# Attention's probabilities and values in high and low parts, and half of the output projection's operand made ahead of the last merge

### What does this kernel compute?

```
proj = rms_norm(x) @ w_in
qa, ka, va, za, aa, ba, qb, kb, vb = split(proj)
o_a = gdn_mixer(qa, ka, va, za, aa, ba, ...)   # gated delta net, 4 heads x 128
o_b = dilated_mixer(qb, kb, vb)                # 8 heads x 64, three dilated windows, merged
x = x + rms_norm(concat[o_a, o_b] @ w_out)

# in each window of dilated_mixer, per head:
s = where(valid, q k^T / 8 + alibi, -inf)
e = exp(s - max(s)); l = sum(e)
o = (e @ v) / l
```

### What was edited?

In attention the values and the transposed probabilities are now kept as two rounded parts. The values are stored with both parts side by side (128 columns per head instead of 64) and loaded per head instead of per pair of heads. `pv` now does, for each block of 128 keys, one rounded matmul of the high probabilities with both parts of the values (128 columns), and one of the low probabilities with the high values (64 columns); before it was one matmul of 64 columns without rounding. ScalarE's copy gives the high part, and a new VectorE instruction, `pt_low`, gives the low part, behind `smax` and `fin` in the same tick; the next transposes and `pv` wait for it. There is one buffer for the transposed probabilities instead of two. `fin` now adds the two sums. The values' tiles come out of PSUM through ScalarE (high) and VectorE (low). Delta net's half of the output projection's operand (`conv` 0) is made ahead of the last merge, and the output projection waits for each half on its own, at its first and its third granule.

```diff
@@ -58,7 +58,7 @@
 GDN_PARTS = [("c", 12, 1, "a"), ("c", 1, 1, "a")]
 Z_PARTS = [("c", GH, 1, "a")]
 QK_PARTS = [("c", 6, 1, "d")]
-KV_PARTS = [("c", 2, 1, "d"), ("r", 4, TT, "adad")]
+KV_PARTS = [("c", 2, 1, "d"), ("r", 4, TT, "dddd")]
 ROW_PARTS = [("r", 4, TT, "adad")] * 2
@@ -165,13 +165,16 @@
     t += [("load", k, 0) for k in range(6 + 2 * h)]
     for u in range(-2, UNITS + 1):
         t.append(("att", u, 0))
+        if h == 0 and u == UNITS:
+            t.append(("conv", 0, 0))
         if h == 0 and u % 8 == 0 and u > 0:
             t.append(("pair", u // 8 - 1, 0))
         if h and u >= 12 and u % 8 in (4, 5, 6):
             t += [("merge", (u - 12) // 8, k) for k in ((0,), (1,), (2, 3))[u % 8 - 4]]
     if h:
-        t += [("idle", 0, 0)] * 3 + [("merge", 3, 0), ("merge", 3, 1), ("idle", 0, 0), ("merge", 3, 2), ("merge", 3, 3)]
-    t += [("conv", k, 0) for k in range(2)]
+        t += [("conv", 0, 0)] + [("idle", 0, 0)] * 2
+        t += [("merge", 3, 0), ("merge", 3, 1), ("idle", 0, 0), ("merge", 3, 2), ("merge", 3, 3)]
+    t += [("conv", 1, 0)]
     return t
@@ -458,11 +463,12 @@
             both_orders = arena_r[:, 10:12, :] if hd % 2 else cT_r[:, 2:4, :]
             return both_orders.rearrange("p b (r c) -> p b r c", r=TT)
-        def v_ring(h, p):
+
+        def v_ring(h, hd):
             if h == 0:
-                return cT[:, 7 + 4 * (p % 2), :].rearrange("p (c d) -> p c d", d=P)
-            return flat(cT[:, 6 + 4 * (p % 2):8 + 4 * (p % 2), :]).rearrange("p (c d) -> p c d", d=P)
+                return cT_r[:, 7 + 4 * (hd % 2), :].rearrange("p (c d) -> p c d", d=2 * AD)
+            return flat(cT_r[:, 6 + 4 * (hd % 2):8 + 4 * (hd % 2), :]).rearrange("p (c d) -> p c d", d=2 * AD)
         def bias_of(hd):
             return arena[:, hd % 2, :]
@@ -470,23 +476,24 @@
         def prob_of(n):
             return arena[:, 4 + n % 2, :]
-        def pt_of(n):
-            return arena[:, 8 + n % 2, :]
+
+        pt_hi, pt_lo = arena_r[:, 8, :], arena_r[:, 9, :]
         def onat_of(p):
             return flat(arena[:, 12 + 2 * (p % 2):14 + 2 * (p % 2), :]).rearrange("p (a i d) -> p a i d", a=2, i=TT)
-        def vs_ring(p):
-
-            return flat(arena[:, 2 + 4 * (p % 2):4 + 4 * (p % 2), :]).rearrange("p (a r d) -> p a r d", a=2, r=TT)
+        def vs_ring(hd):
+
+            return flat(arena_r[:, 2 + 4 * (hd % 2):4 + 4 * (hd % 2), :]).rearrange("p (a r d) -> p a r d", a=2, r=TT)
         def strided(v):
             return v.rearrange("p (c r) -> p r c", r=TT)
         def out_cols(n, a=0):
-            return slice(256 * (n % 2) + a * AD, 256 * (n % 2) + (a + 1) * AD)
+
+            return slice(256 * (n % 2) + 2 * a * AD, 256 * (n % 2) + 2 * (a + 1) * AD)
         def km_of(h, hd):
             return km_all[:, 2 * hd:2 * hd + 2, :] if h else km_ring[:, hd % 2, :, :]
@@ -727,12 +731,13 @@
                 na, nd = EVC[QKV_TURN[h][n]]
                 pool.wait_ge(acc_act, na)
                 pool.wait_ge(acc_dve, nd)
-                if n >= 8:
-                    pool.dma_start(v_dram[h][n - 8], v_slot(h, n - 8)).then_inc(slot_stored[n - 8], 16)
-                    return
                 for part in range(2):
-                    dst = (q_dram if n < 4 else k_dram)[h][part][n % 4]
-                    pool.dma_start(dst, qk_slot(h, n, part)).then_inc(slot_stored[2 * (n % 2) + part], 16)
+                    src = qk_slot(h, n, part)
+                    if n >= 8:
+                        dst, src = v_dram[h][n - 8][:, :, part, :], src.rearrange("p (h d) -> p h d", h=AH)
+                    else:
+                        dst = (q_dram if n < 4 else k_dram)[h][part][n % 4]
+                    pool.dma_start(dst, src).then_inc(slot_stored[2 * (n % 2) + part], 16)
             def vm_load(h, hd):
@@ -777,15 +782,16 @@
                         rows = slice(a * AD, (a + 1) * AD)
                         pool.dma_start(queries(h, hd, b)[rows, :], q_dram[h][(a + b) % 2][p][ch, :]).then_inc(s, 16)
-            def v_load(h, p):
-                s = attn["v_in0"] if p % 2 == 0 else attn["v_in1"]
+            def v_load(h, hd):
+
+                s = attn["v_in0"] if hd % 2 == 0 else attn["v_in1"]
                 for hh in range(h + 1):
                     first = TT - 1 if h and hh == 0 else 0
-                    pool.dma_start(v_ring(h, p)[:, hh * TT + first - (TT - 1) * h:(hh + 1) * TT - (TT - 1) * h, :],
-                                   v_dram[hh][first:, :, p * P:(p + 1) * P].rearrange("i p d -> p i d")).then_inc(s, 16)
+                    pool.dma_start(v_ring(h, hd)[:, hh * TT + first - (TT - 1) * h:(hh + 1) * TT - (TT - 1) * h, :],
+                                   v_dram[hh][first:, :, hd].rearrange("i p a d -> p i (a d)")).then_inc(s, 16)
                     if h:
-                        rows = v_dram[hh].rearrange("i p d -> (i p) d").rearrange("(c r) d -> c r d", r=TT)
-                        pool.dma_start(vs_ring(p)[:, hh, :, :], rows[:, :, p * P:(p + 1) * P]).then_inc(s, 16)
+                        rows = v_dram[hh].rearrange("i p h a d -> (i p) h (a d)").rearrange("(c r) h d -> c r h d", r=TT)
+                        pool.dma_start(vs_ring(hd)[:, hh, :, :], rows[:, :, hd, :]).then_inc(s, 16)
             def bias_load(h, hd):
                 s = attn["bias_in0"] if hd % 2 == 0 else attn["bias_in1"]
@@ -868,9 +874,9 @@
                         u = l
                         if h and u > 0 and u % 8 == 7:
                             exchange(u // 8, False)
-                        if u in (9, 17):
+                        if u > 4 and u % 4 == 1 and u // 4 + 1 < AH:
                             pool.wait_ge(attn["out_psum"], h * UNITS + u - 1)
-                            v_load(h, u // 8 + 1)
+                            v_load(h, u // 4 + 1)
                         if u >= 0 and u % 4 == 2 and u // 4 + 2 < AH:
                             pool.wait_ge(attn["scores"], h * UNITS + u + 2)
                             qk_load(h, u // 4 + 2)
@@ -1082,6 +1089,8 @@
                     pe.wait_ge(w_lo_ok, i + 1)
                     if act0 is not None:
                         pe.wait_ge(act_lo_ok, act0 + 2 * j + 2)
+                    if mix0 is not None and j in (0, 2):
+                        pe.wait_ge(delta["mix_lo"], mix0 + 1 + j // 2)
                     for tt in range(tiles):
                         if j == 0:
                             bank_free(BANK[i] + tt)
@@ -1316,21 +1325,21 @@
                 def pv(u):
                     hd, i = u // TT, u % TT
                     n = h * UNITS + u
-                    p = hd // 2
-                    ch = slice((hd % 2) * AD, (hd % 2 + 1) * AD)
                     if u >= 1:
                         pe.wait_ge(attn["out_sbuf"], n)
                     pe.wait_ge(attn["pT_sbuf"], n + 1)
-                    if u % 8 == 0:
-                        pe.wait_ge(attn["v_in0"] if p % 2 == 0 else attn["v_in1"], 32 * h + (64 if h else 16) * (p // 2 + 1))
+                    if i == 0:
+                        pe.wait_ge(attn["v_in0"] if hd % 2 == 0 else attn["v_in1"], 64 * h + (64 if h else 16) * (hd // 2 + 1))
                     if h == 0:
-                        groups = [[v_ring(h, p)[:, c, ch] for c in range(i + 1)]]
+                        groups = [[v_ring(h, hd)[:, c, :] for c in range(i + 1)]]
                     else:
-                        groups = [[v_ring(h, p)[:, i + c, ch] for c in range(2)], [vs_ring(p)[:, c, i, ch] for c in range(2)]]
+                        groups = [[v_ring(h, hd)[:, i + c, :] for c in range(2)], [vs_ring(hd)[:, c, i, :] for c in range(2)]]
                     for a, values in enumerate(groups):
+                        out = SB[3][:, out_cols(n, a)]
                         for c, v in enumerate(values):
-                            mm = pe.matmul(SB[3][:, out_cols(n, a)], pt_of(n)[:, (2 * a + c) * P:(2 * a + c + 1) * P], v,
-                                           start=(c == 0), stop=(c == len(values) - 1))
+                            keys = slice((2 * a + c) * P, (2 * a + c + 1) * P)
+                            pe.matmul(out, pt_hi[:, keys], v, start=(c == 0), stop=False)
+                            mm = pe.matmul(out[:, 0:AD], pt_lo[:, keys], v[:, 0:AD], start=False, stop=(c == len(values) - 1))
                     mm.then_inc(attn["out_psum"], 1)
                 for what, l, k in MIXER[h]:
@@ -1462,10 +1471,9 @@
             ffn(0, ha, 1, 3, 2)
             ffn(0, ha, 3, 4, 3, 3)
             finish()
-            pe.wait_ge(delta["mix_lo"], 2)
             job[0] = norm(1, 4)
             for _ in range(2):
-                rgroup(hb, 4, TT, 2)
+                rgroup(hb, 4, TT, 2, mix0=0)
             finish()
             ready(4)
             job[0] = norm(2, 5)
@@ -1491,9 +1499,8 @@
             job[0] = mix_job
             ffn(1, ha, 0, 2, 3, 3)
             finish()
-            pe.wait_ge(delta["mix_lo"], 4)
             for _ in range(2):
```

(56 more changed lines are left out.)

### What does the profiler show before the change?

How to read it: one execution, slowest core, us unless ns; L and a number is a source line. 1 busy time by engine, 2 the same in 40 slices (tenths; PEclk the granted TensorE clock), 3 DMA queues, 4 the chain that set the end, 5 groups by cost and what they waited for, 6 DMA issues and landing times.

```text
span 2452.7 us, 31975 instructions
## 1 busy us (share of the span) xinstructions
PE 2419.0 (99%) x12800; PEld 2005.9 (82%) x12800; DVE 1239.4 (51%) x2012; ACT 962.9 (39%) x1503; POOL 442.5 (18%) x605
## 2 busy tenths in 40 slices
PE   8999999999999999999999999999999999999997
PEld 7888888888888888888888877888788888888886
DVE  6353334673555534468845475445453536433334
ACT  6332223432333224645434343487253434322222
POOL 1442000201222221122112242332020012100001
PEclk9999999999999999999999999999999999999998
DMA  7644333535322235344344341664343244533331
GB/s 218 195 153 130 95 95 98 161 92 166 95 61 69 70 103 145 114 166 127 87 119 140 93 127 60 166 144 103 123 130 110 86 146 163 172 95 103 95 95 69
DMA packets 333522, 293.04 MB, mean 119 GB/s; under 512 B 14528, under 2 KB 272832, under 8 KB 332864
## 3 DMA queue, kind: packets, MB, share of 16 engines
q1 hardware_dynamic: 297856, 204.56, 28.1%
q0 software_dynamic: 34336, 86.18, 11.6%
q10 hardware_dynamic: 1184, 0.27, 0.1%
HBM read 257.34 MB, written 33.62 MB: 119 GB/s over the span
## 4 chain that ended last, share of the span: by engine, by line
PE 96%; DVE 1%; ACT 1%; issue 1%; POOL 0%; DMA 0%; SPq 0%; DVEq 0%; ACTq 0%; POOLq 0%
PE acc L1066 18%; PE acc L1068 18%; PE acc L1067 18%; PE acc L1092 10%; PE acc L1094 10%; PE acc L1093 10%; PE side L1332 2%; PE side L1147 1%; PE side L1390 1%; PE side L1256 1%; PE side L1313 1%; PE side L1227 1%; PE side L1239 1%; PE side L1293 0%; PE side L1160 0%
## 5 line engine op out<-in xcount | busy, mean ns | idle before, releaser
L2051 DVE TENSOR_TENSOR w_lo<-w_raw,w_hi 128x1024 fp32r<-128x1024 f32 x384 | 474.1, 1235 | 526.1 <-ACT w_hi L1569 524.3
L1569 ACT ACTIVATE w_hi<-w_raw 128x1024 fp32r<-128x1024 f32 x384 | 405.8, 1057 | 557.4 <-PE acc L1094 314.6
L1066 PE MATMUL acc<-ha_hi,w_hi 128*128 128x512 f32 (+1 forms) x960 | 380.8, 397 | 0.0
L1066 PE MATMUL acc<-hb_hi,w_hi 128*128 128x512 f32 x960 | 373.6, 389 | 0.0
L1068 PE MATMUL acc<-hb_hi,w_lo 128*128 128x512 f32 x960 | 373.5, 389 | 0.0
L1067 PE MATMUL acc<-hb_lo,w_hi 128*128 128x512 f32 x960 | 373.4, 389 | 0.0
L1068 PE MATMUL acc<-ha_hi,w_lo 128*128 128x512 f32 (+1 forms) x960 | 368.6, 384 | 0.0
L1067 PE MATMUL acc<-ha_lo,w_hi 128*128 128x512 f32 (+1 forms) x960 | 367.7, 383 | 0.0
L1092 PE MATMUL acc<-w_hi,act_hi 128*128 128x512 f32 x688 | 273.8, 398 | 0.0
L1094 PE MATMUL acc<-w_lo,act_hi 128*128 128x512 f32 x688 | 268.4, 390 | 0.0
L1093 PE MATMUL acc<-w_hi,act_lo 128*128 128x512 f32 x688 | 268.1, 390 | 0.0
(11 more groups left out here) (405 smaller groups left out, 3378.3 us busy)
## 6 DMA issues: line engine op xcount, KB each, us to landing
w_raw<-in_ffn_w_gate SPq DMA_DIRECT2D x88, 512.0 KB, 3.7
w_raw<-in_ffn_w_up SPq DMA_DIRECT2D x88, 512.0 KB, 3.7
w_raw<-in_ffn_w_down SPq DMA_DIRECT2D x88, 512.0 KB, 3.4
w_raw<-in_w_in SPq DMA_DIRECT2D x56, 512.0 KB, 3.8
x_dram<-xbuf POOLq DMA_DIRECT2D x24, 512.0 KB, 3.0
xbuf<-x_dram POOLq DMA_DIRECT2D x24, 512.0 KB, 6.2
w_raw<-in_w_out SPq DMA_DIRECT2D x16, 512.0 KB, 3.5
w_raw<-in_mem_wq SPq DMA_DIRECT2D x16, 512.0 KB, 4.0
```

What stands on the lines that cost most here:

```text
L1066: pe.matmul(out, hi[:, k, 0:m], xh[:, k, 0:n], start=(k == 0), stop=False)
L1569: act.activation(w_hi[:, j % RING, :], w_raw[:, j % RING, :], ACT.Copy).then_inc(w_hi_ok, 1)
L2051: dve.tensor_tensor(w_lo[:, j % RING, :], w_raw[:, j % RING, :], w_hi[:, j % RING, :].bitcast(F32), ALU.subtract).then_inc(w_lo_ok, 1)
```

### How long did it take before?

| | |
|---|---|
| time, median of 3 runs | 2456.7 us (2456.24 to 2456.84) |
| profiled execution, its own time | 2454.38 us, span 2452.7 us |
| granted TensorE clock, mean | 0.997 of full speed |
| busy: TensorE / VectorE / ScalarE / GpSimd | 2419.0 / 1239.4 / 962.9 / 442.5 us |
| chain that ended last, share of TensorE | 96% |
| values matmuls (L1332): share of that chain; records | 2%; 416 |
| transposes of the probabilities (L1313): records, 800 to 1760 us | 208 |
| TensorE's longest waits: norm (L1147) / `conv`'s low part (L2499) / transposes (L1313) on the copy | 10.0 / 2.2 / 1.3 us, once each |
| VectorE, 128x512 product out of PSUM (L2125), mean | 688 ns |

### Did it help?

Slower: a run takes 0.79% more time than it did.

The kernel became slower: 2476.1 us (median of 4 runs, 2473.69 to 2476.26) against 2456.5 us (2454.5 to 2456.84), a ratio of 1.0079 with a 95% interval of 1.0062 to 1.0097. That is 19.6 us more; the forecast was 2472 us, slower.

The account below looks back on a forecast made before the run. TensorE was taken to bound the kernel (2419.0 us busy of 2452.7). Stalls of 10 and 8 us, minus 2 for the earlier `conv`, about 0 for the matmuls: 16 us slower, 2472 us, range 2455 to 2492.

Parts of the forecast that it names:

- this wait and its place: Next transposes on TensorE need `pt_low`, which VectorE runs after `smax` and `fin`: 0.3 to 0.5 us of stall a tick.
- The size of one stall: TensorE ahead of the next transposes: 0.75 us after six large matmuls, 0.1 after nine, none after twelve.
- a wider `fin`: VectorE, ahead of `pt_low`: a wider `fin` adds perhaps 0.1 us to the 1.36 us chain from the scores.
- The sum of the stalls: Transposes: 10 us over about 24 second-half units, 8 us over 32 first-half units at some 0.25 us each.
- a risk: VectorE's weight splits in the same queue can add to the first half's stall; no size given.
- The matmuls: Values matmuls on TensorE: eight rounded ones per unit take as much as before; nothing counted, 4 us either way.
- The earlier `conv`: Making `conv` earlier gives back at most the 2.2 us wait; counted as 2 us less.
- The rival of the prediction: VectorE far enough ahead for no stalls, 64-column rounded matmuls 0.07 us apart: 12 us less, 2442 us; faster 0.14.

### Why was the prediction right, term by term?

**The main cause.** TensorE waits for the low part of the probabilities. VectorE made it at the end of its tick, behind the maxima (`smax`) that can start only when the tick's scores are there, and behind the output's sum (`fin`), and the transposes of the next unit need it. TensorE, on which nearly the whole kernel depends, stood 21.9 us ahead of those transposes, 2.1 us before the change. With the low part moved ahead of the maxima, and nothing else changed, the kernel took 2463.1 us instead of 2476.1; with the low part left out it took 2457.2 us. The prediction named this wait and its place. The two profiled executions differ by 21.9 us (2476.3 and 2454.4): the waits grew by 19.7 us, the half clock behind the longest of them cost 2.6 us, about 2.8 us came back around the output projection, and 2.4 us are spread over small terms.

**The size of one stall.** It was put at 0.75 us when six large matmuls lie between two ticks, 0.1 us for nine and none for twelve. In the second half the trace of the changed kernel has 0.81 to 0.87 us in four of the nine ticks behind six matmuls (the others less), 0.13 to 0.39 us in ticks behind nine where VectorE was late, and none behind twelve or more. The sum that gave it needed only the kernel before: 1.36 us from the scores to the end of `fin`, 0.1 for a wider `fin` and 0.69 us for a 128x512 product out of PSUM, against 1.39 us of large matmuls. The wider `fin` cost 0.14 us more (0.42 instead of 0.28), not 0.1.

**The sum of the stalls.** 18 us were forecast, 10 in the second half and 8 in the first; they grew by 9.7 us in the first half and 10.0 in the second. The total was right partly by luck: 6.7 us of the 21.9 came from six ticks in which ScalarE's copy was late behind a table load and the exponentials of the next unit, which the prediction had not seen, one of them 2.7 us long. Waits in which VectorE was late, the only ones forecast, come to 15.2 us, 8.4 in the first half and 6.8 in the second. In the first half they were not spread as forecast: 0.25 us in each of 32 units was put down, but the first twelve, all but one of them behind twelve large matmuls, did not wait at all, and sixteen of the other twenty waited 0.65 us on average; in four of these (3.0 us) a weight split of 1.2 us stood ahead of `pt_low` on VectorE, which the prediction had named as a risk. The step that fell short is that it looked only at VectorE: the low part has two engines ahead of it, and the one that comes last counts. The half clock behind the longest wait was in no term of the sum.

A page of the Trainium skill bears on that wait: "ScalarE: Activation LUTs", section "What ACT_TABLE_LOAD costs", gives about 1283 ns for the load, and the trace agrees with 1.28 us. It adds a drain of about 1380 ns for every switch; here the load starts 0.02 us behind the activation before it and the next activation starts 1.29 us behind the start of the load, so the trace shows no such drain on either side, and the measurement decides.

**The matmuls.** Nothing was counted for them, 4 us either way, because the loading of 128 weight columns, not the columns streamed, sets the distance. That held. For the values, loads of weights start 0.11 us apart in both kernels, for matmuls of 128 and of 64 columns alike. With the low part moved forward, so that hardly a wait disturbs the ticks, transposes, values and scores of all 64 units took 0.5 us longer than before. The values matmuls themselves start 0.15 and 0.08 us apart in turn, 0.11 on average, against 0.10 before; and the first of them follows the transposes 0.06 us sooner (0.38 us for four transposes instead of 0.44), which gives most of it back.

The Trainium skill, page "TensorE: Matmul & The Clock Gate", section "LDWEIGHTS (loading the stationary operand)", gives the time of a load as columns divided by 1.2 in ns, by which an estimate for 128 columns is 107 ns; the trace agrees as to the distance of the loads' starts, 0.11 us, while the records of the loads themselves last 0.14 to 0.19 us.

**The earlier `conv`.** The second part of the change, delta net's half of the output projection's operand made ahead of the last merge, was put at 2.2 us of gain at most, the length of TensorE's wait for the low part. That bound was too small at its place: with this part alone on the kernel before, the traces show 3.1 us gained around the output projection. The wait went from 2.2 to 0.8 us, and the half clock that had followed it for 3.4 us was gone at that place. 3.4 us at half the clock are 1.7 us of lost work; the prediction counted a wait as its length alone. The whole time fell by 3.7 us (ratio 0.9986, 0.9978 to 0.9995, which is 1.2 to 5.4 us), so the total by itself does not exclude 2.2.

**The rest.** Of what the changed kernel keeps when the low part is left out, 5.6 us more than the kernel with the earlier `conv` alone (2457.2 against 2451.6) are spread over small terms: 2.6 us of waits at the transposes beyond those of the kernel before, some of them for the copy into the one buffer that is left; about 2.2 us inside the ticks; and 1.0 us at the start of the first half's mixer, whose first instructions on VectorE now stand behind the values' low parts. None of these was isolated.

The rival of the prediction, a faster kernel because VectorE is far enough ahead and narrow rounded matmuls come closer together, failed on both conditions: VectorE was late in 32 ticks, and the matmuls came no closer on average, 0.11 us apart against 0.10 (0.08 behind one of 64 columns, but 0.15 behind one of 128).

### What carries over to other kernels?

When side work is cut into ticks between the instructions of a busy engine, add up the chain from the last thing that the tick produces to the first thing that the next tick needs, in the order in which each engine runs it, and compare it with the shortest gap between ticks. An instruction that the next tick waits for belongs as early in its engine's tick as its own operands allow, ahead of work whose result is needed a tick later: that order alone was worth about 13 us here. Do the sum for every engine in the chain, not only for the one that gets the new instruction.

### What did the runs show that was not expected?

A wait of TensorE can cost more than its length. In the kernel before, the granted clock fell to 0.50 (1.2 GHz) for 3.4 us right behind the 2.2 us wait ahead of the output projection; in the changed kernel it fell to 0.50 for 6.8 us, just behind the wait of the late copy, 2.5 us by the view of waits (2.7 counted from starts). Six large matmuls in that stretch start 0.43 us apart instead of 0.23, and with the two ticks around them it cost 2.6 us. The same tick is followed by a stretch at half clock in the other runs too, with `pt_low` ahead of `smax` (first line, behind a wait of 3.0 us), with `pt_low` left out (second, behind 2.0 us) and with the earlier `conv` alone (third, behind 1.3 us):

```profile
1610.30:1613.70 3.40, 3.40 (x13) 3.01 (x13) 1.97 (x7) 1.75 (x7) 1.86 (x3) 0.50 0.76 155
...
1608.70:1612.10 3.40, 3.14 (x12) 2.74 (x12) 1.25 (x6) 2.42 (x7) 1.21 (x2) 0.50 1.04 230
...
1605.60:1609.00 3.40, 3.12 (x9) 2.68 (x10) 1.14 (x6) 2.42 (x9) 1.88 (x3) 0.50 1.23 216
```

In the kernel before the clock stayed full behind the same wait of 1.3 us; the runs don't show what decides it.
